# Order of the query groups in heads 1 to 6 of differential attention, on eight cores

### Which function is being tuned?

```python
def run_trunk(x, ...):                      # 4 layers: A, B, A, B; an MLP behind each
    for i in range(DEPTH):
        h = rms_norm(x, norm_mix_g[i])
        if i % 2 == 0: o, k, v = diff_prompt(...) or diff_sample(...)   # mixer A
        else:          o, k, v = swa_prompt(...) or swa_sample(...)     # mixer B
        x = x + o
        x = x + sq_relu_mlp(rms_norm(x, norm_mlp_g[i]), mlp_w_up[i], mlp_w_down[i])
    return rms_norm(x, final_norm_g), ...

def diff_attn_core(q, k, v, bias, mask, lam):          # 8 heads, two softmax maps each
    s = jnp.einsum('bqhmd,bkhmd->bhmqk', q, k) * (A_DK ** -0.5)
    s = s + jnp.transpose(bias, (2, 3, 0, 1))[None]
    if mask is not None:                               # prompt: keys up to the query's chunk
        s = jnp.where(mask, s, NEG)
    p = jax.nn.softmax(s, axis=-1)
    a = p[:, :, 0] - lam * p[:, :, 1]
    return jnp.einsum('bhqk,bkhe->bqhe', a, v)

def diff_out(o, subln_g, w_o, lam_init):
    o = rms_norm(o, subln_g) * (1.0 - lam_init)
    return o.reshape(B, S, A_V) @ w_o
```

### Which lines change?

In heads 1 to 6 of mixer A, in both of its layers, the groups run in the order 0, 3, 1, 4, 2, 6, 5, 7, 8 in place of 0 to 8. Heads 0 and 7 keep the order 0 to 8. The output sums of a pair of heads take their tiles in the order of the pair's second head: new for the pairs of heads 0/1, 2/3 and 4/5, and the old one for the last pair. No step, tile or item is added or removed.

```diff
+GROUPS_IN = [range(9) if h in (0, 7) else (0, 3, 1, 4, 2, 6, 5, 7, 8) for h in range(8)]
-STEPS_A = [(h, gi, si == 0, si == len(g["merged"]) - 1, subs)
-           for h in range(8) for gi, g in enumerate(GA) for si, subs in enumerate(g["merged"])]
+STEPS_A = [(h, gi, si == 0, si == len(GA[gi]["merged"]) - 1, subs)
+           for h in range(8) for gi in GROUPS_IN[h] for si, subs in enumerate(GA[gi]["merged"])]
...
-OT_ORDER = [t for g in GA for t in g["tiles"]]
+OT_ORDER = [[t for gi in GROUPS_IN[2 * pair + 1] for t in GA[gi]["tiles"]] for pair in range(4)]
...
-        self.sums.extend(("O", self.li, pair, t, dh) for t in OT_ORDER for dh in sum_halves(t))
+        self.sums.extend(("O", self.li, pair, t, dh) for t in OT_ORDER[pair] for dh in sum_halves(t))
...
-            return t_fill, (li, "O", max(w[2], 3) if w[2] > 1 else w[2], OT_ORDER[-1], 1)
+            return t_fill, (li, "O", max(w[2], 3) if w[2] > 1 else w[2], OT_ORDER[3][-1], 1)
```

### What does the profiler show before the change?

The page is one execution under the profiler, slowest core; times in us unless marked ns, Lnnn a source line. Parts: engine busy times, 40 slices in busy tenths (PEclk is TensorE's granted clock), DMA queues, the critical chain, the costliest instruction groups (busy, mean ns, idle before and its releaser), DMA issues.

```text
span 3362.2 us, 73706 instructions; the slowest of 8 cores (3352.2 to 3362.2 us)
## 1 busy us (share of the span) xinstructions
PE 3240.5 (96%) x24434; PEld 1771.4 (53%) x24434; DVE 1731.9 (52%) x3343; ACT 1463.0 (44%) x2786; POOL 792.5 (24%) x1392
## 2 busy tenths in 40 slices
PE   6999999999998999999999999999999989999999
PEld 4666665444444544444457666644444455444444
DVE  6456546445346664353454655564444566534444
ACT  4666676213125761131247667742221267412212
POOL 2555552110110001111135555511010100010100
PEclk9999999999999999999999999999999999999999
DMA  6956572868454346584567456457574542655653
GB/s 152 121 81 90 82 100 49 96 84 101 64 88 73 45 62 101 70 113 58 87 106 100 79 83 94 70 75 97 85 98 70 80 59 39 99 80 90 109 74 91
DMA packets 565386, 285.51 MB, mean 85 GB/s; under 512 B 304378, under 2 KB 522468, under 8 KB 565028
## 3 DMA queue, kind: packets, MB, share of 16 engines
q0 software_dynamic: 275648, 173.24, 40.6%
q1 hardware_dynamic: 289380, 107.57, 16.7%
HBM read 360.10 MB, written 43.78 MB: 120 GB/s over the span
## 4 chain that ended last, share of the span: by engine, by line
PE 88%; issue 3%; DVE 3%; ACT 3%; DMA 2%; POOL 0%; SPq 0%; DVEq 0%; ACTq 0%; POOLq 0%
PE ps L1382 27%; PE ps L1415 26%; PE ps L1166 7%; PE ps L1211 6%; PE ps L1136 4%; PE ps L1365 3%; PE ps L1345 3%; PE ps L1183 3%; PE ps L1250 3%; PE ps L1296 2%; ACT ARENA L1520 1%; PE ps L1274 1%; PE ps L1398 1%; PE ps L1309 1%; ACT ARENA L1549 1%
## 5 line engine op out<-in xcount | busy, mean ns | idle before, releaser
L1382 PE MATMUL ps<-HT,RING 128*128 128x512 bf16 (+1 forms) x5120 | 922.0, 342 | 1.4 <-ACT ARENA L1577 0.9
L1415 PE MATMUL ps<-RING,ARENA 128*128 128x512 bf16 x4096 | 889.6, 379 | 1.6 <-DMA RING<-mlp_w_down 1.6
L1577 ACT ACTIVATE ARENA<-ps 128x512 f32<-128x512 f32 (+1 forms) x640 | 321.3, 523 | 1255.9 <-PE ps L1382 1243.8
L1588 DVE TENSOR_TENSOR X<-ps,X 128x512 f32<-128x512 f32 x768 | 525.7, 689 | 609.0 <-PE ps L1415 460.7
L1382 PEld LDWEIGHTS ps<-HT,RING 128*128 128x128 bf16 x5120 | 431.3, 98 | 491.1 <-issue 7.9
L1415 PEld LDWEIGHTS ps<-RING,ARENA 128*128 128x128 bf16 x4096 | 399.8, 98 | 481.3 <-issue 2.5
L1856 DVE TENSOR_TENSOR ARENA<-ARENA 128x512 bf16<-128x512 f32 (+1 forms) x640 | 371.8, 598 | 532.4 <-ACT ARENA L1577 531.9
L1520 ACT ACTIVATE ARENA<-ps 128x1024 bf16<-128x1024 f32 (+2 forms) x608 | 554.9, 962 | 144.1 <-PE ps L1136 142.6
L1876 POOL DMA_DIRECT2D RING<-mlp_w_up x128 | 112.8, 883 | 1281.4 <-PE ps L1415 429.9
L1166 PE MATMUL ps<-ARENA 128*128 128x129 bf16 x4640 | 335.2, 222 | 14.4 <-DVE ARENA L1716 7.8
L1166 PEld LDWEIGHTS ps<-ARENA 128*128 128x128 bf16 x4640 | 293.1, 99 | 65.9 <-issue 36.3
(11 more groups left out here) (119 smaller groups left out, 2585.9 us busy)
## 6 DMA issues: line engine op xcount, KB each, us to landing
RING<-mlp_w_up POOLq DMA_DIRECT2D x128, 512.0 KB, 9.1
RING<-mlp_w_down POOLq DMA_DIRECT2D x128, 512.0 KB, 14.1
a_k_prompt<-ARENA SPq DMA_DIRECT2D x128, 128.0 KB, 2.1
a_v_prompt<-ARENA SPq DMA_DIRECT2D x128, 128.0 KB, 2.7
RING<-a_w_qkv POOLq DMA_DIRECT2D x48, 256.0 KB, 8.1
RING<-b_w_qkv POOLq DMA_DIRECT2D x18, 512.0 KB, 6.5
X<-x_prompt SPq DMA_DIRECT2D x16, 512.0 KB, 8.5
y_prompt<-ARENA SPq DMA_DIRECT2D x16, 512.0 KB, 2.6
```

The source lines that it names most:

```text
L1382: m = pe.matmul(PS[bank][:, 0:m1 - m0], ring_w(w, 256)[:, c, (fcc % 2) * 128:(fcc % 2) * 128 + 128], hT_ap(c, m0, m1), start=(c == 0), sto ...
L1415: m = pe.matmul(PS[bank][0:R, :], AT_ap(fcc, lc, lc + R), ring_o(w, fcc % 2, dh), start=(fcc == 0), stop=(fcc == 7))
L1577: act.activation(out=rel_ap(relus % 3, m1 - m0), in_=PS[BANK[it]][:, 0:m1 - m0], func=AF.Relu).then_inc(a_relu.sem, a_relu.up(it[1:]))
L1588: return dve.tensor_tensor(X[0:R, t, dh * 512:dh * 512 + 512], PS[bank][0:R, :], X[0:R, t, dh * 512:dh * 512 + 512], ALU.add)
```

### What were the times without the change?

| what | value |
|---|---|
| time, median of 3 (lowest to highest) | 3371.69 us (3365.83 to 3615.5) |
| the profiled execution's own time | 3363.37 us |
| its span, slowest of 8 cores | 3362.2 us (cores 3352.2 to 3362.2) |
| TensorE matmul busy | 3240.5 us, 96% |
| VectorE busy | 1731.9 us, 52% |
| ScalarE busy | 1463.0 us, 44% |
| GpSimd busy | 792.5 us, 24% |
| mean granted TensorE clock, cores | 0.991 to 0.995 |
| chain that ended last | PE 88%, issue 3%, DVE 3%, ACT 3%, DMA 2% |

### What did the forecast say?

TensorE was taken as the bound where the change acts. From about 3369 us, 7 us less waiting (a third of about 21 us) gave 3362 us, with a range from 3345 to 3380 us.

### Faster or slower?

Run time stayed within half a per cent, up by 0.42%.

The kernel became slower by a little: the ratio to the kernel before is 1.0042, 95% interval [1.0028, 1.0056], which is about 14 us of 3370. The plain median of 15 runs is 3439.89 us (3380.78 to 3686.72); it is no measure of the change, as in 8 of the 15 runs one die ran at a lower clock than the other, and the ratio leaves those out. The profiled execution took 3389.37 us.

What follows compares the result with a forecast made beforehand.

Steps and rivals of the forecast that it cites:

- TensorE is the bound, no work is removed, at most 36 us can move: Mixer A, twelve heads: only TensorE's idle 2.6 to 3.0 us per head can move, at most 36 us.
- A third of the waits for exp and bias goes away: In the twelve changed heads, longer groups between short ones take away a third of about 21 us of waits, 7 us.
- About 21 of the 28.4 us can be touched: Of 28.4 us TensorE waits for bias (7.8), accumulator copy (6.2) and exp (14.4), about 21 lie in twelve of sixteen heads.
- each head waits 1.5 us more, 3387 us: Twelve heads: second-place four-step group needs keys and queries early, shifts fills; 1.5 us more each, 3387 us; own chance not given.

### Why was the prediction wrong?

The prediction was 3362 us, 7 us less than before, with a range that ended at 3380; the kernel came out 0.42% slower, about 14 us.

- **"TensorE is the bound, no work is removed, at most 36 us can move": right as a bound on the gain.** The six heads in two layers moved by 13.7 us, and the busy times of ScalarE and VectorE stayed as they were. But all that was said to move was TensorE's idle time. In head 2 of layer 0 its idle time doubled, from 2.5 to 5.0 us, and its busy time rose too, from 60.08 to 61.80 us, at a mean granted clock of 0.97.
- **"A third of the waits for exp and bias goes away": this step failed, in its sign.** Over the whole span on core 7 the waits of scores for exp rose from 14.4 to 22.3 us and those of value products for the bias multiplications from 7.8 to 9.4. The argument counted only what a longer group puts between short ones. It did not count what ScalarE and TensorE have to do at the new seams. Behind the one-step group the four-step group starts with steps at full width: ScalarE works through the accumulator's copy (0.59 us) and two exps (1.95 us), while TensorE has only half a projection (1.04 us), the one small step's products (0.51 us) and half of the next scores (0.40 us), and the next scores wait 0.56 us. In two kernels that both do VectorE's scaling early (see the main cause below), putting that group third, behind the two-step one, brought the waits for exp down by 3.3 us (22.9 to 19.6, means of six cores) and made the six heads 3.7 us shorter. At the four-step group itself they fell from 6.1 to 2.1 us, and at the five-step group, now right behind it, they rose from 4.7 to 6.1. With the sample's group ahead of the six-step group the bias wait fell by 3.5 us and the waits for exp rose by 4.9, as the seven-step group came to wait 8.6 us behind the six-step one, where in the kernel before it waited 1.8 us behind the same group. So the neighbour in front does not settle it alone, and what decides which group waits stays open.
- **"About 21 of the 28.4 us can be touched": too large.** The prediction took about 21 of the 28.4 us of waits to lie in the twelve heads that change, as they are twelve of sixteen. Counted item by item on core 7, these heads hold 13.5 (9.5 for exp, 3.7 for bias, 0.3 for the accumulator's copy), and the two- and three-step groups only 1.8 of them. What the spreading did take away was small: as means of six cores, 1.9 us of bias waits at the two- and four-step groups and 0.7 us of waits for the accumulator's copy, while 3.2 us of bias waits came up at the six-step group.
- **What the prediction left out is the main cause.** VectorE multiplies a pair's output weights by the gain once, before the pair's first output sum. The program puts that item down by its own estimate of time, and in the new order the estimate ran out directly behind a whole key/value projection of TensorE. VectorE takes its items in order, so it copied the projection (0.69 us), did a bias multiplication (0.28 us) and then the scaling (1.17 us), and TensorE stood idle for 2.45 us in front of the sum. In the kernel before the scaling was done ahead of that projection's copy and the sum had 0.19 us to wait. The late scaling comes in heads 2 and 4 of both layers: 9.6 us a core in four waits, against 0.8 before. With the scaling alone moved ahead of the copy, and every other item left in place, the ratio fell from 1.0042 to 1.0013, heads 2 and 4 were 8.1 us shorter and the wait was gone. With all groups in the old order, the scaling late and the sums half a projection later, the kernel took 1.0016, showed four such waits, 8.6 us a core, and lost 4.5 us in the six heads. So this one item carries between a third (0.16 of 0.42%) and two thirds (0.29) of the loss, and no group has to move for it to cost. In return the waits of sums and projections for VectorE to add earlier sums to the residual X fell, from 8.6 us on core 7 to 2.9 us, which hid some of it.
- **The rival, "each head waits 1.5 us more, 3387 us": right in direction and near in size, wrong in its reason.** The mean was 13.7 / 12 = 1.1 us a head, but unevenly: +5.7 us in the two layers' head 2 against -2.1 in head 3. It named keys and queries asked for early, and fills, banks and cache loads shifted against each other, which is too wide to be tested. Of the first, the scores' waits for the copy of a projection hardly changed (4.6 to 4.7 us, mean of six cores). That its size came near is luck.
- **The range** was drawn from the waits for exp and bias alone. Any item that the program places by its modelled clock could land elsewhere, and this wasn't allowed for.

What stays open: with the scaling ahead of the copy and the four-step group third the six heads still take 2.0 us more than before: heads 1, 5 and 6 are 5.6 us longer, heads 2, 3 and 4 are 3.6 us shorter. Which seam holds that wasn't tried.

### What carries over to other kernels?

When a program interleaves the work of several engines by a modelled clock, a change of order moves every item that the clock places. List the items that another engine must finish before TensorE can go on and that come rarely (a scaling of weights, a cast), and look what stands ahead of each in its own engine's queue: such an item belongs ahead of the copy that waits for TensorE's current work, not behind it. Counting near-full engines by their average share misses this: here VectorE was busy 51% of the span and idle for 1.58 us right before it became the engine that TensorE waited for. And before reordering groups of unequal length, look at each new seam, for the steps that start behind a short group as much as for the ends that are spread out.

### What was not expected of the hardware?

A wait of 2 to 3 us can cost more than itself. These are windows of the changed kernel before and behind TensorE's wait of 2.45 us for the scaling in head 2 of layer 0 (PEclk is the granted clock, as a share of the full one):

```profile
core 7: us, PE busy (x) PEld busy (x) DVE busy (x) ACT busy (x) POOL busy (x), PEclk, DMA share, GB/s
198.00:202.30 4.30, 1.91 (x19) 1.47 (x16) 2.30 (x5) 1.43 (x2) 3.73 (x7) 1.00 0.79 99
202.30:205.70 3.40, 3.34 (x26) 2.40 (x26) 1.72 (x5) 0.00 (x0) 0.85 (x3) 0.50 0.25 63
205.70:209.00 3.30, 3.23 (x34) 2.02 (x30) 2.30 (x6) 2.16 (x5) 0.61 (x1) 1.00 0.00 0
```

TensorE had worked 1.91 of 4.30 us; then the granted clock was 0.50, 1.2 of 2.4 GHz, for 3.4 us in which it was busy nearly all the time, and 16 value products took 1.94 us where the new order with the scaling moved ahead of the copy has 1.08. That is the rise of TensorE's busy time in this head. In the stretches of heads 1 to 6 the traces of all eight cores hold 12 such falls in the kernel after, each within 2 us of the end of one of the 32 waits for the scaling (on core 7 only the first of the four), 5.5 us a core at the lower clock; 7 on cores 0 to 3 with the groups in the old order and the scaling late, each as near to one of 16 such waits, 6.0 us a core (cores 4 to 7 ran at a lower mean clock there and aren't counted); one in the kernel before; and none in any of the three kernels with the scaling early. In 5.5 us at half the clock TensorE can do what takes 2.8 us at the full one, so by this estimate the falls cost at most 2.8 us a core, within the 7.9 us that heads 2 and 4 lost. The cores bear it out: heads 1 to 6 of both layers take 729.5 us on core 5, which had no fall, and 738.3 us on core 4, which had four with 17.1 us at the lower clock. The Trainium skill, "TensorE: Matmul & The Clock Gate", section "What's actually happening", gives the idle state 1.2 GHz and the busy one 2.4 GHz; the trace's two values, 0.50 and 1.00, agree.

The same scaling of 128x2048 bf16 takes two different times, and which one goes with what GpSimd does beside it. In the six traces, all cores, it ran 384 times. In 88 cases no GpSimd instruction that had begun by 0.1 us after the scaling's start was still running 0.3 us after it: these took 0.74 to 0.75 us each. In the other 296 there was one: 290 took 1.03 to 1.22 us. The remaining six, all in the changed kernel, took 0.75 us (one 0.88), and beside the five of 0.75 GpSimd's own multiplication took 1.20 us where it took 0.64 beside the slow ones. Four waits of TensorE for the scaling in the changed kernel are 2.02 us, the shortest of the 32; all four have a scaling of 0.75 us, where the usual wait of 2.49 us has one of 1.21. So about 0.5 us of the usual wait goes with GpSimd's work at that moment. No run moved that work alone.
